# Halo rows of the output projection as four column tiles, positions spread by a matmul, latent query weights in four pieces

## The chip, the cores and the metric

The kernel runs as one program on the 8 cores of one Trainium2 chip. Each core has five engines with their own instruction queues: TensorE (PE in the profile, its weight loads PEld), VectorE (DVE), ScalarE (ACT), GpSimd (POOL) and SyncE (SP). Here GpSimd and SyncE mostly issue copies. The cores come in two dies, 0 to 3 and 4 to 7; they do not talk to each other in this program. The metric is the time of one execution in device microseconds (us), of the slowest core.

## The reference

One residual block on x of 4 sequences x 2048 positions x 2048 features:

```python
h = rmsnorm(x, g_attn_pre)
q_sb, k_sb, v_sb, c_q, c_kv, k_rope = split(h @ w_in)        # 1024, 1024, 1024, 512, 256, 64 columns
o_sb = stick_breaking_attention(q_sb, k_sb, v_sb)            # 8 heads of 128, strictly causal
q  = rmsnorm(c_q, g_cq) @ w_uq                               # 8 heads: 128 plain + 64 rotary
kv = rmsnorm(c_kv, g_ckv) @ w_ukv                            # 8 heads: 128 key + 128 value
q_rope, k_rope = apply_rope(.., cos(pos * inv_freq), sin(pos * inv_freq))
o_mla = mla_attention(q, k, k_rope, v)                       # softmax, causal by chunks of 64
mixed = concat(rmsnorm(o_sb, g_out_sb), rmsnorm(o_mla, g_out_mla))
x = x + rmsnorm(mixed @ w_o, g_attn_post)
h = rmsnorm(x, g_ffn_pre)
u = causal_depthwise_conv(h @ w_up, conv_w, conv_b)          # width 3 over positions
x = x + rmsnorm((gelu(u_gate) * u_val) @ w_down, g_ffn_post) # 5632 inner columns
```

## The kernel before, in words

Two cores share a sequence. Each computes keys and values for all 2048 positions, and queries, outputs and the feed-forward part for its own eight blocks of 128 positions. The convolution looks two positions back, so every own block carries two **halo** positions ahead of it. They are computed along with the own ones as far as the attention's outputs: a slot holds two blocks, CH = 260 = 2 x (2 + 128) columns, and there are four slots. The output projection treats the 16 halo rows (2 for each of 8 blocks) as a ninth row block, number 8.

The order on every engine is written out by hand, with semaphores between the engines. Stages, by the profile's time: projections (`a_pe`, `a_act` and so on, 0 to 196 us), stick-breaking attention (`b_`, to 601), latent attention (`c_`, to 790), a barrier of all engines, output projection with the two norms (`d_`, to 952), up-projection with convolution and gelu (`e_`), down-projection (`f_`).

*Projections.* x comes transposed, as 32 tiles of 512 KB on SyncE's queue. A group of four tiles is 256 positions; ScalarE squares each tile (L407), TensorE sums the squares with a matrix of ones (`group`, L304), ScalarE makes the reciprocal root (L415, L417), VectorE writes the normed xT (`norm`, L528). GpSimd's queue loads the weights in this order: positions 0, wckv (after the fifth x tile), positions 1, wkr, wk, wv. `table` on VectorE turns positions into angles in two halves of 1024 (L508 to L519), ScalarE takes their sine (L421). TensorE starts the projections with ckv (L334, needs wckv), then the rotary key kr (L354, needs wkr), then the first head's keys (unit K 0, L314, needs wk).

After the last x tile is normed GpSimd issues wcq (the latent query weights, 2048 x 512) and wq. TensorE then computes cq slot by slot: four column groups j of 16 matmuls (L385), ScalarE squares each (L483), TensorE sums the squares (L393), ScalarE makes the root (L488, L490), VectorE writes cqnT (L594), and the next slot's group j may overwrite its bank. Between the slots stand *units* of the first head: K 3 and V 6 after slot 0, Q 0 and V 7 after slot 1, Q 1 after slot 2, Q 2 and Q 3 after slot 3 (`first`). The wait ahead of all this is for the whole of wcq, all of ckvnT and the normed x:

```python
        u = 9
        pe.wait_ge(s_wcq, 16)
        pe.wait_ge(s_ckn, 8)
        pe.wait_ge(s_rs, 8)
```

*Output projection.* `oH` gathers the 16 halo columns of both attentions' outputs. For each row block i and each quarter n of the 2048 output columns, `project` runs 8 matmuls per attention (L1243, L1245), the 128 (or 16) rows as stationary operand and 512 columns of `wo` moving, into one of three pairs of PSUM banks. ScalarE scales one half by its norm (`scaled`, L1311), VectorE adds the other (`summed`, L1376). Then, per block: ScalarE the row statistics (`y_stat`, L1318 to L1322), VectorE the post-norm (`y_norm`, L1382, which for the first block waits for the rows `gpost_b` and `gffn_b`, both loaded after the barrier), VectorE `residual` (L1388), ScalarE `x_stat` (L1327 to L1331), VectorE `x_norm` (L1394), TensorE the transposes two blocks later (`turn`, L1259). VectorE's order in step i is y_norm(i-1), summed(i,0), residual(i-1), summed(i,1), x_norm(i-1), summed(i,2), summed(i,3). TensorE may overwrite a pair of banks when VectorE has summed it three quarters earlier:

```python
                b = 2 * (g % 3)
                if g >= 3:
                    pe.wait_ge(s_y, g - 2)
```

The outputs' own norms need sums of squares over all heads. For the halo they come from one matmul per head whose stationary operand is the 16 packed halo columns (`sqhH`, L767 and L1015; `sqmH`, L1015 and L1103).

## Time and profile before

| what | value |
|---|---|
| median of 3 runs | 1877.19 us (1876.93 to 2213.39) |
| profiled execution | 1876.05 us, span of its slowest core 1874.7 us |
| spans of the 8 cores | 1868.8 to 1874.7 us |
| busy, share of the span | TensorE 95%, VectorE 43%, ScalarE 39%, GpSimd 6% |

Stages of the slowest core (busy us of each engine, and the granted TensorE clock as a share of full speed):

| stretch, us | TensorE | VectorE | ScalarE | clock |
|---|---|---|---|---|
| 0 to 50 | 20.80 | 29.30 | 15.55 | 0.90 |
| 50 to 100 | 44.16 | 37.15 | 27.98 | 0.93 |
| 100 to 150 | 46.14 | 34.91 | 18.89 | 0.97 |
| 150 to 200 | 46.04 | 9.17 | 13.84 | 1.00 |
| 792 to 809 | 16.84 | 2.22 | 2.40 | 0.84 |
| 850 to 880 | 29.84 | 19.09 | 19.53 | 1.00 |
| 926 to 940 | 9.71 | 7.94 | 7.79 | 1.00 |
| 940 to 950 | 7.28 | 1.65 | 3.39 | 0.66 |

The highest of the three runs is a disturbed one and isn't compared with. A row of a view reads: time of the start, duration, engine and line, operation, what it writes and from what, count, and in brackets the idle time before it and what ended that.

### The profile page before, as it was taken

What the parts mean: (1) busy time and instruction counts of PE and PEld (TensorE: products, weight loads), DVE (VectorE), ACT (ScalarE), POOL (GpSimd) and SP (SyncE); (2) the same over time, 40 slices, a digit from 0 to 9 for tenths busy, and PEclk for the clock granted to TensorE, in tenths of its full rate; (3) what the DMA queues carried; (4) which work ended last, traced back from release to release, by engine and by line L of the source; (5) the groups of instructions that cost most, each with busy time, mean ns of one, the idle gap of its engine ahead of it and who ended that gap; (6) DMA issues with size and microseconds to landing.
All of it is one profiled execution on the core that took longest, in us unless ns stands there. A gap on an engine that the chain in (4) does not pass through costs nothing.

```text
span 1874.7 us, 36850 instructions; the slowest of 8 cores (1868.8 to 1874.7 us)
## 1 busy us (share of the span) xinstructions
...
## 2 busy tenths in 40 slices
...
GB/s 232 221 61 43 35 14 45 13 46 24 24 32 34 127 58 11 27 135 135 141 85 84 74 69 80 79 69 75 84 69 69 86 94 114 133 79 79 75 151 201
DMA packets 42139, 155.11 MB, mean 83 GB/s; under 512 B 4704, under 2 KB 6112, under 8 KB 39520
## 3 DMA queue, kind: packets, MB, share of 16 engines
...
q8 instruction: 117, 1.92, 0.4%
q14 instruction: 54, 0.44, 0.1%
...
## 4 chain that ended last, share of the span: by engine, by line
PE 89%; DMA 3%; DVE 3%; ACT 2%; issue 2%; SPq 0%; ACTq 0%; DVEq 0%; POOL 0%; POOLq 0%
PE psA L1457 16%; PE psB L1457 16%; PE psA L1606 6%; PE psB L1606 6%; PE psB L750 5%; PE psB L755 4%; PE psB L752 3%; PE psA L1243 2%; PE psA L1245 2%; PE psA L1617 2%; PE psB L1617 2%; PE psA L1085 2%; PE psB L1063 2%; PE psA L1086 2%; PE psB L1070 2%
## 5 line engine op out<-in xcount | busy, mean ns | idle before, releaser
L1457 PE MATMUL psA<-h2T,wu 128*128 128x260 bf16 x2752 | 312.0, 274 | 0.7 <-DVE Y L1495 0.7
L1457 PE MATMUL psB<-h2T,wu 128*128 128x260 bf16 x2752 | 312.0, 274 | 0.0
L1457 PEld LDWEIGHTS psA<-h2T,wu 128*128 128x128 bf16 x2752 | 268.7, 98 | 37.1 <-issue 1.0
L1457 PEld LDWEIGHTS psB<-h2T,wu 128*128 128x128 bf16 x2752 | 268.8, 98 | 36.2
L925 DVE TENSOR_TENSOR Am<-EZ,EC 128x520 bf16<-128x520 f32 (+1 forms) x160 | 107.8, 674 | 195.7 <-ACT EC L887 194.6
L1468 ACT ACTIVATE A<-psB,gp_s 128x1040 f32<-128x1040 f32 x44 | 53.6, 1217 | 255.0 <-PE psB L1457 252.7
L1487 DVE SCALAR_TENSOR_TENSOR A<-psB,gp_s,A 128x1032 f32<-128x1032 f32 x44 | 56.9, 1293 | 187.6 <-ACT A L1468 187.6
L1468 ACT ACTIVATE A<-psA,gp_s 128x1040 f32<-128x1040 f32 x44 | 53.6, 1217 | 214.8 <-PE psA L1457 211.2
L887 ACT ACTIVATE EC<-psA 128x520 f32<-128x520 f32 (+1 forms) x160 | 92.8, 580 | 86.7 <-PE psA L830 86.2
L1606 PE MATMUL psB<-wdp,G 128*128 128x512 bf16 x517 | 118.4, 379 | 0.6
L1606 PE MATMUL psA<-wdp,G 128*128 128x512 bf16 x517 | 118.3, 379 | 0.6
L1487 DVE SCALAR_TENSOR_TENSOR A<-psA,gp_s,A 128x1032 f32<-128x1032 f32 x44 | 56.9, 1293 | 138.3 <-ACT A L1468 138.3
L1118 ACT ACTIVATE Pm<-psA 128x520 bf16<-128x520 f32 (+1 forms) x160 | 89.1, 557 | 65.4 <-PE psA L1086 42.9
L750 PE MATMUL psB<-xT,wk 128*128 128x512 bf16 x426 | 110.5, 378 | 1.2 <-issue 0.2
L872 ACT ACTIVATE EZ<-psA 128x520 f32<-128x520 f32 (+1 forms) x160 | 92.9, 581 | 39.5 <-PE psA L811 18.8
L1625 ACT ACTIVATE junkF<-psA 128x512 bf16<-128x512 f32 x16 | 9.6, 597 | 239.0 <-PE psA L1606 207.8
L755 PE MATMUL psB<-wv,xT 128*128 128x256 bf16 x768 | 99.4, 272 | 0.0
L894 ACT ACTIVATE SP<-EZ 128x520 bf16<-128x520 f32 (+1 forms) x160 | 97.1, 607 | 0.1
L1637 DVE TENSOR_TENSOR y<-psA,gfp_b 128x512 f32<-128x512 f32 x12 | 8.3, 692 | 205.3 <-ACT junkF L1625 205.3
L1606 PEld LDWEIGHTS psB<-wdp,G 128*128 128x128 bf16 x528 | 51.7, 98 | 62.3
L1606 PEld LDWEIGHTS psA<-wdp,G 128*128 128x128 bf16 x528 | 51.6, 98 | 62.1
L1204 POOL DMA_DIRECT2D wu<-wup_p x88 | 46.5, 534 | 751.7 <-PE psB L1457 526.0
...
## 6 DMA issues: line engine op xcount, KB each, us to landing
...
xr<-x_own SPq DMA_DIRECT2D x8, 1024.0 KB, 8.2
x1s<-yv SPq DMA_DIRECT2D x8, 1024.0 KB, 5.8
...
```

The lines of the kernel that those rows point to most:

```text
L750: r = mm(PS(b, 0, 512), wk[:, i, :], xT[:, i, n * 512:(n + 1) * 512], start=(i == 0), stop=(i == 15))
L755: r = mm(PS(b, 256 * (i // 16), 256 * (i // 16) + 256), xT[:, k, t * 128:(t + 1) * 128], wv[:, k, :], start=(k == 0), stop=(k == 15))
L872: act.activation(EZ[t % 3][:, :, lo:CH], psA[:, 0:2, lo:CH], AF.Exp).then_inc(s_ez, 1)
L887: act.activation(EC[:, :, lo:CH], psA[:, 2:4, lo:CH], AF.Exp).then_inc(s_ec, 1)
L894: act.activation(SPt[t % 2][:, :, lo:CH], EZ[t % 3][:, :, lo:CH], AF.Ln, bias=1.0).then_inc(s_spl, 1)
L925: dve.tensor_tensor(Am[i % 2][:, :, lo:CH], EZ[i % 3][:, :, lo:CH], EC[:, :, lo:CH], ALU.mult).then_inc(s_am, 1)
L1118: act.activation(Pm[t % 3][:, :, lo:CH], psA[:, b:b + 2, lo:CH], AF.Exp, scale=SC_ML).then_inc(s_p, 1)
L1457: r = mm(PS(4 * hh + s, 0, CH), wu[i][hh][:, k, :], h2T[:, k, s, 0:CH], start=(k == 0), stop=(k == 15))
L1468: act.activation(A0[hh][:], PST(4 * hh)[:, :, 0:CH], AF.Identity, scale=gp[:, CW2 + col:CW2 + col + 1], bias=gp[:, CB + col:CB + col + 1]) ...
L1487: dve.scalar_tensor_tensor(A1[hh][:], U[:, :, 1:CH - 1], gp[:, CW1 + col:CW1 + col + 1], A0[hh][:, :, 2:CH], ALU.mult, ALU.add).then_inc(s ...
L1606: r = mm(PS(tb, 0, 512), G[:, c, tb * 128:(tb + 1) * 128], wdp[cc][:, q, :], start=(c == 0), stop=(c == NCT - 1))
L1617: r = mm(PS(tb, 0, 512), G[:, c, tb * 128:(tb + 1) * 128], wdp[c // 4][:, c % 4, :], start=(c == 0), stop=(c == NCT - 1))
```

## The change

*Positions.* GpSimd no longer copies the positions to 128 partitions in two halves. One row of 2048 integers is copied to one partition (`posi`), VectorE casts it to fp32 in two halves (`posf`), and TensorE multiplies a column of 128 ones (`oner`) with it, 512 columns at a time, into banks 6 and 7 (`positions`); the first step of `table` reads the PSUM. The first half stands ahead of the x groups on TensorE, the second between the first and the second group.

*wcq.* The host packs it as four pieces of 128 columns, each copied with a semaphore of its own; TensorE waits for piece j ahead of slot 0's group j.

*Halves.* `first` takes the halves of a unit to run. Half of the first unit behind each slot now stands ahead of the slot's sums, the other half behind them.

*Halo rows.* `project_halo` runs the 64 matmuls of block 8 with the quarters innermost: quarter n writes PSUM partitions 32n to 32n + 15 of bank 0 (stick-breaking) or 1 (latent). `scaled_halo` and `summed_halo` evacuate the four strips after the last matmul. Blocks 0 to 7 may write the other two pairs of banks without waiting. For this the halo's scale must stand on all four groups of 32 partitions, so `sqhH` and `sqmH` are now zeroed tiles of four times 32 columns that hold the 16 halo columns four times, and the sums of squares come out on 128 partitions.

The semaphore of the third norm row joins that of the other two.

GpSimd's queue from its first copies on, in `a_pool`: posi is the row of positions, tmpi the copied halves. Before:

```order
L265 DMA tmpi<-pos_ctx 128x1024
L269 DMA wckv_53<-wckv_p 128x2x2048 [waits xa_loaded4]
L265 DMA tmpi<-pos_ctx 128x1024 [waits table_step]
L272 DMA wkr_52<-wkr_p 128x2048
L273 DMA wk_48<-wk_p 128x2048
L275 DMA wv_49<-wv_p 128x2x2048 [waits x_normed]
L278 DMA wcq_84<-wcq_p 128x4x2048 [waits x_normed,x_summed]
```

The same queue after:

```order
L271 MEMSET oner 1x128
L272 DMA posi<-pos_ctx 1x16x128
L274 DMA wckv_53<-wckv_p 128x2x2048 [waits xa_loaded4]
L275 DMA wkr_52<-wkr_p 128x2048
L276 DMA wk_48<-wk_p 128x2048
L278 DMA wv_49<-wv_p 128x2x2048 [waits x_normed]
L282 DMA wcq_87<-wcq_p 128x2048 [waits x_normed,x_summed]
L282 DMA wcq_87<-wcq_p 128x2048 x3
```

The copy between wckv and wkr is gone, and with it its wait for VectorE's table; wcq is four copies in its old place.

TensorE at slot 0 of the latent queries (xO is the own part of the normed x, sqk the squares). Before:

```order
L385 MATMUL psA<-xO_44,wcq_84 128x260 [waits wcq_loaded,ckv_normed,x_rsqrt,own_selected]
L385 MATMUL psA<-xO_44,wcq_84 128x260 x63
L393 MATMUL psB<-sqk_76,cbf_s 128x260 [waits cq_squared,ckv_ln]
L393 MATMUL psB<-sqk_76,cbf_s 128x260 x3
L314 MATMUL psB<-xT_43,wk_48 128x512 [waits first_head_evac,wk_loaded]
L314 MATMUL psB<-xT_43,wk_48 128x512 x15
```

The same place after:

```order
L404 MATMUL psA<-xO_44,wcq_87 128x260 [waits ckv_normed,x_rsqrt,own_selected,wcq_loaded0]
L404 MATMUL psA<-xO_44,wcq_87 128x260 x15
L404 MATMUL psA<-xO_44,wcq_87 128x260 [waits wcq_loaded1]
...
L404 MATMUL psA<-xO_44,wcq_87 128x260 [waits wcq_loaded3]
...
L321 MATMUL psB<-xT_43,wk_48 128x512 [waits first_head_evac,wk_loaded]
L321 MATMUL psB<-xT_43,wk_48 128x512 x7
L413 MATMUL psB<-sqk_79,cbf_s 128x260 [waits cq_squared,ckv_ln]
L413 MATMUL psB<-sqk_79,cbf_s 128x260 x3
L321 MATMUL psB<-xT_43,wk_48 128x512 [waits wk_loaded]
```

Eight of K 3's sixteen matmuls moved ahead of the sums, and each group of the slot waits for its own piece.

TensorE at the start of the output projection. Before:

```order
L1243 MATMUL psA<-wo_1861,oH_12801 16x512 [waits phase_barrier,o_halo_packed,wo_loaded]
L1243 MATMUL psA<-wo_1861,oH_12801 16x512 x7
L1245 MATMUL psA<-wo_1861,oH_12801 16x512 x8
L1243 MATMUL psA<-wo_1861,oH_12801 16x512 x8
...
L1243 MATMUL psA<-wo_1861,oH_12801 16x512 [waits o_summed]
...
L1243 MATMUL psA<-wo_1861,oT_sb_1849 128x512 [waits o_summed]
```

The same place after:

```order
L1272 MATMUL psA<-wo_1900,oH_12857 16x512 [waits phase_barrier,o_halo_packed,wo_loaded]
L1272 MATMUL psA<-wo_1900,oH_12857 16x512 x63
L1284 MATMUL psA<-wo_1900,oT_sb_1889 128x512 x8
L1286 MATMUL psA<-wo_1900,oT_ml_1914 128x512 x8
L1284 MATMUL psB<-wo_1900,oT_sb_1889 128x512 x8
L1286 MATMUL psB<-wo_1900,oT_ml_1914 128x512 x8
L1284 MATMUL psA<-wo_1900,oT_sb_1889 128x512 [waits o_summed]
```

All 64 halo matmuls stand in one run without a wait, and block 0's first wait for VectorE comes at its third quarter.

The diff, cut:

```diff
 def a_pool():
-    def positions(i):
-        pool.dma_start(out=tmpi[:], in_=bass.AP(pos_ctx, i * 1024, [[0, 128], [1, 1024]])).then_inc(s_pos, 16)
-
-    positions(0)
+    pool.memset(oner[:], 1.0).then_inc(s_cset, 1)
+    pool.dma_start(out=posi[:], in_=pos_ctx.ap()).then_inc(s_pos, 16)
     pool.wait_ge(s_xa[4], 16)
     pool.dma_start(out=wckv[:], in_=wckv_d.ap(), max_dma_last_dim=8192).then_inc(s_wckv, 16)
-    pool.wait_ge(s_tab, 1)
-    positions(1)
...
-    pool.dma_start(out=wcq[:], in_=wcq_d.ap(), max_dma_last_dim=8192).then_inc(s_wcq, 16)
+    for j in range(4):
+        pool.dma_start(out=wcq[:, j, :, :], in_=wcq_d.ap()[j], max_dma_last_dim=8192).then_inc(s_wcq[j], 16)
 def a_pe():
+    def positions(i):
+        pe.wait_ge(s_posf, i + 1)
+        if i > 0:
+            pe.wait_ge(s_ds, 1)
+        for q in range(2):
+            r = mm(PS(6 + q, 0, 512), oner[:], posf[:, (2 * i + q) * 512:(2 * i + q + 1) * 512], start=True, stop=True)
+        r.then_inc(s_posb, 1)
+
+    pe.wait_ge(s_cset, 5)
+    positions(0)
     pe.wait_ge(s_cbf, 16)
     group(0)
+    positions(1)
     group(1)
...
-    pe.wait_ge(s_wcq, 16)
     pe.wait_ge(s_ckn, 8)
...
             if s > 0:
                 pe.wait_ge(s_cqn, 4 * (s - 1) + j + 1)
+            else:
+                pe.wait_ge(s_wcq[j], 16)
...
+        first(u, (0,))
         pe.wait_ge(s_cqs, 4 * (s + 1))
...
         r.then_inc(s_cql, 1)
-        for _ in F0_CQ[s]:
+        first(u, (1,))
+        u += 1
+        for _ in F0_CQ[s][1:]:
             first(u)
             u += 1
 def a_dve():
+    dve.wait_ge(s_pos, 16)
+    for i in range(2):
+        dve.tensor_copy(posf[:, i * 1024:(i + 1) * 1024], posi[:, i * 1024:(i + 1) * 1024]).then_inc(s_posf, 1)
 def d_pe():
+    def project_halo():
+        for g in range(2):
+            for f in range(8):
+                for n in range(4):
+                    r = mm(PS(g, 0, 512, 32 * n, 32 * n + 16), oH[:, g, f, :], wo[:, 8 * g + f, n * 512:(n + 1) * 512],
+                           start=(f == 0), stop=(f == 7))
+        r.then_inc(s_om2, 4)
...
-            if g >= 3:
+            if g >= 6:
                 pe.wait_ge(s_y, g - 2)
 def d_act():
+    def scaled_halo():
+        act.wait_ge(s_om2, 4)
+        for n in range(4):
+            q0, q1 = 32 * n, 32 * n + 16
+            act.activation(tp[0][q0:q1, :], PS(0, 0, 512, q0, q1), AF.Identity, scale=rso[q0:q1, 0, 8:9]).then_inc(s_tp, 1)
 def d_dve():
+    def summed_halo():
+        for n in range(4):
+            q0, q1 = 32 * n, 32 * n + 16
+            dve.wait_ge(s_tp, n + 1)
+            dve.scalar_tensor_tensor(yv[0][0:16, n * 512:(n + 1) * 512], PS(1, 0, 512, q0, q1), rso[q0:q1, 1, 8:9],
+                                     tp[0][q0:q1, :], ALU.mult, ALU.add).then_inc(s_y, 1)
 def unit_mm(u, i):     # the same in munit_mm and behind c_pe's loop
-    r = mm(PS(b, 16, 18, 0, 16), sqhH[:].rearrange("p a b -> p (a b)"), cbf[:, ONES, 0:2], start=True, stop=True)
+    r = mm(PS(b, 16, 18), sqhH[:].rearrange("p a b -> p (a b)"), cbf[:, ONES, 0:2], start=True, stop=True)
 def b_dve():           # the same in c_dve
-    dve.tensor_copy(sqhH[:], sqh[:].rearrange("p s (e c) -> p (s e) c", c=HC)[:, :, 0:2]).then_inc(s_oqh, 1)
+    dve.tensor_copy(packed_halo(sqhH), every_quadrant(sqh)).then_inc(s_oqh, 1)
```

## Rows read from the trace of the kernel before

**Rows 1.** The chain of waits, 0 to 200 us: start, duration, what.

```profile
122.48 18.60 DMA wcq<-wcq_p
```

**Rows 2.** The timeline, 0 to 60 us.

```profile
12.25 0.81 DVE L508 TENSOR_SCALAR tang<-tmpi,gp_s 128x1024 f32<-128x1024 int32 x1 [12.25 <-DMA tmpi<-pos_ctx]
...
20.14 0.70 POOL L269 DMA_DIRECT2D wckv<-wckv_p  x1 [17.79 <-DMA xa<-x_p]
...
36.10 8.87 PE L334 MATMUL psA<-xT,wckv 128*128 128x512 bf16 x31 [10.03 <-DMA wckv<-wckv_p]
...
40.20 0.81 DVE L508 TENSOR_SCALAR tang<-tmpi,gp_s 128x1024 f32<-128x1024 int32 x1 [6.41 <-DMA tmpi<-pos_ctx]
...
45.57 3.61 PE L354 MATMUL psB<-xT,wkr 128*128 128x512 bf16 x16 [0.61 <-DMA wkr<-wkr_p]
...
50.65 3.61 PE L314 MATMUL psB<-xT,wk 128*128 128x512 bf16 x16 [1.03 <-DMA wk<-wk_p]
...
56.15 0.60 PE L304 MATMUL psA<-sq,cbf_s 128*128 128x256 bf16 x4 [1.89 <-ACT sq L407]
```

**Rows 3.** VectorE's waits, 812 to 925 us: us in total, times, longest.

```profile
DVE yv L1382 <- ACT rsA L1322: 23.4, 8, 2.9
```

**Rows 4.** The timeline, 862 to 881 us.

```profile
865.42 2.35 DVE L1394 SCALAR_TENSOR_TENSOR xnb<-yv,rsA,gffn_b 128x2048 bf16<-128x2048 f32 x1 [2.29 <-ACT rsA L1331]
...
880.18 2.35 DVE L1394 SCALAR_TENSOR_TENSOR xnb<-yv,rsA,gffn_b 128x2048 bf16<-128x2048 f32 x1 [2.29 <-ACT rsA L1331]
```

**Rows 5.** The timeline, 924 to 962 us.

```profile
941.47 1.01 PE L1259 MATMUL psB<-cbf_s,xnb 128*128 128x128 bf16 x8 [5.42 <-DVE xnb L1394]
```

**Rows 6.** The timeline, 117 to 180 us.

```profile
117.93 1.02 PE L369 MATMUL psB<-krt,pairsum_s 128*128 128x512 f32 x2
...
138.39 1.41 DVE L583 SCALAR_TENSOR_TENSOR ckvnT<-psA,gp_s,rbk 128x512 bf16<-128x512 f32 x2
...
141.53 8.92 PE L385 MATMUL psA<-xO,wcq 128*128 128x260 bf16 x64 [3.06 <-DMA wcq<-wcq_p]
...
172.28 7.26 PE L385 MATMUL psA<-xO,wcq 128*128 128x260 bf16 x64
```

**Rows 7.** Stretches: us, busy PE, PEld, DVE, ACT, POOL, clock, DMA, GB/s.

```profile
141.50:145.20 3.70, 3.67 (x20) 2.73 (x21) 3.70 (x2) 0.39 (x1) 0.00 (x0) 0.59 0.27 53
```

**Rows 8.** TensorE's waits, 140 to 196 us: us in total, times, longest.

```profile
PE psB L393 <- ACT sqk L483: 3.0, 4, 0.7
...
PE psA L385 <- DVE cqnT L594: 0.2, 1, 0.2
```

**Rows 9.** The timeline, 783 to 830 us.

```profile
791.22 0.44 SPq L1208 DMA_DIRECT2D gffn_b<-grow  x1
...
791.59 3.57 PE L1243 MATMUL psA<-wo,oH 128*16 128x512 bf16 x8 [1.22 <-DVE oH L1363]
...
797.96 1.89 PE L1243 MATMUL psA<-wo,oH 128*16 128x512 bf16 x8
...
808.63 0.68 ACT L1311 ACTIVATE tp<-psA,rso 16x512 f32<-16x512 f32 x1 [2.78 <-PE psA L1245]
808.64 1.67 PE L1243 MATMUL psA<-wo,oT_sb 128*128 128x512 bf16 x7 [0.16 <-issue]
809.41 0.74 DVE L1376 SCALAR_TENSOR_TENSOR yv<-psA,rso,tp 16x512 f32<-16x512 f32 x1 [2.71 <-ACT tp L1311]
...
813.03 2.34 DVE L1382 SCALAR_TENSOR_TENSOR yv<-yv,rsA,gpost_b 16x2048 f32<-16x2048 f32 x1 [2.88 <-ACT rsA L1322]
```

**Rows 10.** TensorE's timeline, 635 to 636 us.

```profile
635.08 0.34 PE L1014 MATMUL psB<-cbf_s,sqm 128*128 128x2 bf16 x8
635.35 0.17 PE L1015 MATMUL psB<-cbf_s,sqmH 128*16 128x2 bf16 x1
635.46 0.23 PE L1085 MATMUL psA<-qn,kn 128*128 128x130 bf16 x1
```

**Rows 11.** Copies issued from 783 to 960 us: count, KB each, median us to landing.

```profile
gffn_b<-grow SPq DMA_DIRECT2D x1, 1024.0 KB, 15.0
```

More of the change, by code:

```diff
@@ L236, in build_program @@
     AR.release(*[f"xa{i}" for i in range(NXB)], "sq0", "sq1", "sq2", "sq3")
-    wcq = AR.alloc("wcq", [128, 16, 512], BF16)
+    wcq = AR.alloc("wcq", [128, 4, 16, 128], BF16)
     wq = AR.alloc("wq", [128, 16, 128], BF16)
@@ L383, in a_pe @@
                     pe.wait_ge(s_cqn, 4 * (s - 1) + j + 1)
+                else:
+                    pe.wait_ge(s_wcq[j], 16)
                 for k in range(16):
-                    r = mm(PS(j, 0, CH), wcq[:, k, j * 128:(j + 1) * 128], xO[:, s, k, 0:CH], start=(k == 0), stop=(k == 15))
+                    r = mm(PS(j, 0, CH), wcq[:, j, k, :], xO[:, s, k, 0:CH], start=(k == 0), stop=(k == 15))
                 r.then_inc(s_cq, 1)
+            first(u, (0,))
             pe.wait_ge(s_cqs, 4 * (s + 1))
@@ L705, in build_program, with packed_halo, every_quadrant @@
     s_oqh = sem("osb_halo_packed")
+    def packed_halo(tile):
+        return bass.AP(tile, 0, [[128, 128], [32, 4], [2, 8], [1, 2]])
+    def every_quadrant(tile):
+        return bass.AP(tile, 0, [[4 * CH, 128], [0, 4], [HC, 8], [1, 2]])
     def b_pool():
+        pool.memset(sqhH[:], 0.0).then_inc(s_cset, 1)
         for h in range(8):
@@ L1263, in d_pe @@
         pe.wait_ge(s_wo, 64)
-        for i in range(9):
+        project_halo()
+        for i in range(1, 9):
             project(i)
```

101 lines of the change are left out of this document (55 added, 46 removed).

## The prediction

> **What bounds the kernel now.** The engine table was read first: TensorE is busy 95% of the span, no other engine half of it, so only a place where TensorE stands still, or where work leaves it, can give time. I then followed the chain of waits and each engine's waits through the two stages that the change edits: the projections (0 to 196 us) and the output projection (790 to 950 us).
>
> In the projections the chain runs over the load of wcq, from its issue at 122.48 to 141.1 us [rows 1], and before that TensorE waits for three weights in a row: 10.03 us for wckv, 0.61 for wkr, 1.03 for wk [rows 2]. They are copies of one GpSimd queue and end those waits in its order, at 36.10, 45.57 and 50.65; the second positions copy, queued between wckv and wkr, ends VectorE's wait at 40.20 [rows 2]. It therefore holds wkr and wk back by about 40.2 - 36.1 = 4.1 us.
>
> In the output projection TensorE looks like the bound, busy 29.84 of the 30 us from 850 to 880 (the table of stages above), but it isn't what ends the stage. After 812 us VectorE waits for ScalarE's statistics (23.4 us in eight waits before the post-norm [rows 3], 2.29 more before each pre-norm [rows 4]), and no wait of its list names a matmul. Its order y_norm, summed, residual, summed, x_norm, summed, summed is a ring with ScalarE: x_norm starts at 865.42 and again at 880.18, a period of 14.76 us per block [rows 4], and the last one ends a 5.42 us TensorE wait at 941.47 [rows 5]. What moves the start of this ring moves the end of the stage; what only frees TensorE doesn't.
>
> **The change part by part.** The sum is made against the profiled execution, 1876.05 us with a span of 1874.7; it is 1.1 under the median of 1877.19, to which I apply the differences.
>
> *Positions.* Two copies of 512 KB, one row repeated over 128 partitions, become one row of 8 KB. Added: two casts of one partition on VectorE, four fp32 matmuls on TensorE, and a first table step that reads PSUM. The casts aren't in the trace; the table's first step, as long per partition, takes 0.81 us [rows 2], and I take that for each. An fp32 matmul of 512 columns is two records and 1.02 us warm [rows 6], so at most 2 us at half the clock; two of them are under 4 us. The first copy landed only at 12.25 us, where the table began [rows 2]; a row of 8 KB should be in some 6 us earlier, and the table begins near 10, 2 us earlier. The second pair stands between two groups of x sums, ahead of the wckv wait of 10 us, which hides it; without that cover it costs up to 4 us. What leaves: 512 KB ahead of the x tiles and 512 KB ahead of wkr. wckv is issued at 20.14, when the fifth x tile lands [rows 2]: about four copies of 512 KB since 12.25, 2 us each, so one fewer in the queue is worth 2 us. Afterwards wckv lands near 34, wkr 5.4 later (the 9.5 from 36.10 to 45.57 less 4.1) and wk 5 behind that, at 44.5, while TensorE, with 9 us of ckv and 3.6 of kr ahead, arrives there at 47. The two later waits go (1.6) and the first ends 2 us sooner: 3.6, of which I take 3.5. Bounds: 1.6 if the x tiles don't come earlier, 5.5 if wckv gains 4. The second table, which now begins when VectorE's norms end and not at 40.20, ends near 42, ahead of ScalarE's sine, so nothing is late behind it.
>
> *wcq in four pieces.* GpSimd issues four copies for one, at the 0.70 us of wckv's issue [rows 2] each, so wq, queued behind them, is issued some 2 us later; it lands around 145 and is first wanted near 167. The pieces cover the same 18.60 us [rows 1], so one each 4 to 5 us: the first near 128, the last near 141, and TensorE takes 1.8 us for a piece. What is late next is ckvnT: its second half ends at 138.39 + 1.41 = 139.80 [rows 6], so the first matmul starts at 139.85 instead of 141.53, 1.7 us. The 64 matmuls behind the present 3.06 us gap take 8.92 us, against 7.26 for the same 64 at 172.28 [rows 6], and the granted clock stands at 0.59 there [rows 7], that is mostly at 1.2 GHz after that standstill. The gap becomes 1.4 us; after the gap of 1.89 us at 56.15 four matmuls of 256 columns took 0.60 [rows 2], the rate of the full clock, so I expect the 1.66 back as well: 3.3 (bounds 1.6 with the clock still falling, and 3.3).
>
> *Halves.* The sums wait 0.74 us for ScalarE's last square, four times, 3.0 in all [rows 8]. Half of the next unit now stands in front. K 3 (eight of 512 columns, 1.7 us) and Q 0 and Q 2 (eight of 260, 0.88 us) cover it. But every half delays the sums, and with them Ln, Exp and cqnT. In slot 2 only half of Q 1 is left behind the sums, and TensorE already waits 0.2 us there for cqnT [rows 8]: the way from the sums to the next matmul is the same, and the sums start 0.88 - 0.74 = 0.14 later, so slot 2 loses 0.14. 3 x 0.74 - 0.14 = 2.1. Bounds: -0.6 (all four like slot 2) and 3.0.
>
> *Halo projection.* 64 matmuls with 16 stationary columns run one behind the other from 791.59 to 808.64, 17.05 us [rows 9]; the first 16 of them need 6.4 us (to 797.96), the later ones (808.64 - 797.96) / 48 = 0.22 each. They become 16 rounds of four, each in its own strip of 32 columns. The trace shows no two matmuls side by side, so the price is bounded: 16 rounds at the slow pitch, 6.4 us, if the four overlap; 17 us if they don't. I take the first, since each writes its own partitions and nothing else in the rows is shared: eight matmuls of two columns with their weight loads pass from 635.08 to 635.35 [rows 10], so issue alone would hold four to 0.14. The Trainium skill, "TensorE: Matmul & The Clock Gate", section "Measured speedup vs the span model", has 2.38 times for three such strips; by it, as an estimate, the halo would take 17.05 / 2.38 = 7.2 us, no run here has shown it yet, and the sum below would stay as it is.
>
> With overlap TensorE is done at 798.0 instead of 808.64, 10.6 us. That isn't the gain. The four results now come together: ScalarE 4 x 0.68 and VectorE 0.74 behind the last [rows 9] give the halo's sum at 802.0, and the row statistics take another 2.9 (from 809.41 + 0.74 to 813.03 now), to 804.9. y_norm also waits for both norm rows, and the second lands 15.0 us after its issue [rows 11] at 791.22 [rows 9], at 806.2, now hidden behind the long projection. The ring starts at 806.3 instead of 813.03: 6.7 us. TensorE, which may run three groups into the next block, then waits for VectorE some 1 us at the fourth group and 1 us at the first transposes; that costs nothing further, as the ring is the bound. Bounds: 8.1 if the norm rows land 1.4 us sooner, -1.9 if nothing overlaps.
>
> *The rest.* The halo's sums of squares get 128 stationary columns instead of 16, 16 times; at most the 0.11 us between such a matmul and its successor [rows 10], 1.8 in all, at least nothing; VectorE copies 64 elements instead of 16, 0.05 us, which the attention loop's slack hides but for the last (0.05). I take nothing. The one semaphore for the third norm row is already past its count when it is asked for.
>
> Sum: 3.5 + 3.3 + 2.1 + 6.7 = 15.6 us; everything between and behind waits on events, so it shifts. The profiled execution would be 1860.5 and the median 1861.6; I give 1861.
>
> **Rivals.** *Front unmoved* (17%): x tiles and weights fill the DMA queues at their own rate, and the new matmuls delay the second group, so that wckv lands where it did and at most part of the 3.5 comes: 1863.5 to 1865. For it: ckv's wait is 10 us, six times those behind the positions copy. Against: the copy's 4.2 us of queue are in the rows.
>
> *No overlap* (10%): the strips run one after another, so the change does not do what it says. The projection still takes 17 us, and its results are evacuated all at the end rather than one by one, 1.9 us later than the 809.41 + 0.74 now. The ring starts 1.9 us late: 1877.2 - 8.9 + 1.9 = 1870.2.
>
> *A drain at every strip* (3%), the one that ends slower: if a matmul must leave the array before one in another strip enters, each costs its whole length of 0.38 us (seven take 1.67 at 0.215 a step [rows 9]) instead of the 0.22 pitch: 64 x 0.38 plus 4 us of slow clock is 28 us, 11 more than now, and 1.9 for the evacuation: 1877.2 - 8.9 + 13.1 = 1881. It decides from a mean pitch of (17.05 + 8.9 - 1.9) / 64 = 0.376 us on, so it has to cost all of it. The Trainium skill, "TensorEngine Tiling (Array Packing)", section "Key Properties", says that changing the tiling mode drains the engine and changing only the tile does not; no row here shows either, and by that rule this rival would be out.
>
> **How the numbers follow.** The forecast has 70% and 1861; its own parts reach from 1855.5 (all upper bounds: 5.5 + 3.3 + 3.0 + 8.1 + 1.8 = 21.7) to about 1866. The range for 8 in 10 runs from 1855 to 1870, with the first two rivals inside and the drain outside. About 2% (37.5 us) is what a measurement of this kernel can tell from no change; no case reaches it on either side: 96% within, 2% on each side.
>
> **What would show it.** In the changed kernel: the halo's 64 matmuls within about 7 us, in groups of four; the first y_norm 15.4 us after the barrier, ending a wait that names a DMA, and x_norm still 14.7 us apart; the first ckv matmul near 34 us and no wait at wk; the first cq matmul right behind ckvnT with a clock near 1; no wait at the cq sums but about 1 us at the start of slot 3. I am wrong if the ring's period grows because ScalarE or VectorE meets new waits, if the norm rows land later than 806.2, or if the positions row lands late enough to hold the first norm.

## The result and the profile after

The changed kernel takes 1858.82 us (median of four runs, 1858.41 to 1859.02) against 1876.93 us for the kernel before on the same chip: 0.9901 of it (95% interval 0.9888 to 0.9915), 18.1 us less. Disturbed runs, such as one of 2213.39 us of the kernel before, are left out of all the times and ratios below. The forecast was 1861 in a range of 1855 to 1870. By the limit of 2% the two kernels count as the same; the interval excludes 1.

One profiled execution of each kernel, read at the same events on all eight cores, shows where the time came from. The first three columns, the barrier and the span are moments in us from the start, the others durations between events; each is the median of eight cores, except the last column, the longest span of a core. The projections end with ScalarE's last copy ahead of the attention. The barrier is read at the issue of the first copy behind it. "Ring" is the time from the first y_norm to the last x_norm (in e8_rows_cover_tail and e12_warm to the first half of it). The rows of the experiments are for the next section.

| kernel | first ckv matmul | wcq issued | first cq matmul | from there to the end of the projections | attention, to the barrier | barrier | barrier to first y_norm | ring | last x_norm to the end | span | longest span |
|---|---|---|---|---|---|---|---|---|---|---|---|
| before | 35.1 | 121.5 | 140.5 | 54.0 | 594.5 | 788.8 | 21.6 | 125.8 | 936.4 | 1872.8 | 1874.7 |
| after | 32.8 | 117.1 | 134.9 | 49.6 | 594.1 | 778.6 | 14.5 | 126.2 | 936.4 | 1856.1 | 1858.0 |
| e1_split_rows | 32.9 | 117.2 | 134.9 | 49.6 | 594.1 | 778.9 | 14.0 | 126.2 | 936.5 | 1855.5 | 1855.9 |
| e2_same_strip | 33.1 | 116.8 | 134.6 | 49.6 | 594.2 | 779.0 | 21.2 | 126.2 | 936.6 | 1863.0 | 1864.1 |
| e3_halo_only | 35.4 | 120.8 | 140.1 | 54.0 | 594.1 | 787.9 | 14.0 | 126.6 | 936.9 | 1865.7 | 1867.8 |
| e4_no_halves | 33.3 | 117.1 | 134.9 | 52.3 | 594.4 | 782.1 | 14.4 | 126.2 | 936.2 | 1858.9 | 1862.3 |
| e5_wcq_whole | 33.3 | 116.8 | 136.2 | 51.3 | 594.8 | 782.2 | 14.3 | 126.2 | 936.2 | 1859.2 | 1862.8 |
| e6_pos_dma | 36.2 | 123.1 | 140.9 | 49.6 | 594.0 | 784.3 | 14.3 | 126.6 | 936.5 | 1861.5 | 1863.8 |
| e8_rows_cover_tail | 33.2 | 117.7 | 135.4 | 48.8 | 594.7 | 778.8 | 12.6 | 126.2 | 935.8 | 1853.7 | 1855.3 |
| e9_less_pe | 32.7 | 116.9 | 134.7 | 49.6 | 594.1 | 779.0 | 14.3 | 126.2 | 936.3 | 1856.2 | 1857.7 |
| e10_pos_halo | 32.4 | 116.2 | 135.3 | 54.0 | 594.8 | 783.9 | 14.1 | 126.2 | 936.2 | 1860.6 | 1862.4 |
| e11_norm_first | 35.0 | 123.0 | 140.8 | 49.6 | 594.1 | 785.1 | 14.1 | 126.2 | 936.3 | 1861.8 | 1863.8 |
| e12_warm | 33.1 | 117.2 | 134.9 | 48.8 | 594.6 | 778.2 | 11.4 | 126.2 | 935.2 | 1851.5 | 1852.8 |

Of the 16.7 us between the spans of the first two rows the front gave 4.4 (to the issue of wcq), the way from there to the first cq matmul 1.2, the cq slots 4.4, the attention 0.4 and the output projection 6.7 (7.1 ahead of the ring, 0.4 lost in it). These are differences of medians and add up to 17.1.

**The front.** The timeline of the changed kernel from 0 to 60 us, core 3 (start, duration, engine, line, operation, in brackets the idle time before and what ended it), which answers to [rows 2]:

```profile
6.59 1.28 DVE L585 CAST posf<-posi 1x1024 f32<-1x1024 int32 x2 [6.59 <-DMA posi<-pos_ctx]
...
7.42 3.75 PE L353 MATMUL psB<-posf,oner 1*128 1x512 f32 x4 [7.42 <-DVE posf L585]
...
11.29 1.34 DVE L529 TENSOR_SCALAR tang<-psB,gp_s 128x1024 f32<-128x1024 f32 x1 [3.41 <-PE psB L353]
...
16.68 0.42 ACT L439 ACTIVATE rsb<-rsb 128x256 f32<-128x256 f32 x1
...
17.40 0.73 POOL L274 DMA_DIRECT2D wckv<-wckv_p  x1 [15.03 <-DMA xa<-x_p]
...
20.54 12.75 DVE L550 SCALAR_TENSOR_TENSOR xT<-xa,gp_s,rsb 128x256 bf16<-128x256 f32 x32
...
33.44 9.84 PE L341 MATMUL psA<-xT,wckv 128*128 128x512 bf16 x32 [9.66 <-DVE xT L550]
...
43.12 3.62 PE L372 MATMUL psB<-xT,wkr 128*128 128x512 bf16 x16
...
47.00 3.62 PE L321 MATMUL psB<-xT,wk 128*128 128x512 bf16 x16
```

wckv is issued at 17.40 us instead of 20.14 (median of the cores 16.6 instead of 19.4), and the waits at wkr and wk are gone, as forecast. But the wait of the first ckv matmul now ends with VectorE's norm and not with the landing of wckv: the norm could start at 17.1, when ScalarE's root is done, and starts at 20.54, when the first half of the table is through. The two are close: wckv landed 0.2 to 1.3 us before that matmul on the eight cores, at 32.0 us in the median, against 34.9 before.

**The cq slots.** The timeline of core 3 from 117 to 190 us and the stretch behind the first cq matmul (columns as in [rows 7]); they answer to [rows 6] and [rows 7]:

```profile
134.19 1.41 DVE L608 SCALAR_TENSOR_TENSOR ckvnT<-psA,gp_s,rbk 128x512 bf16<-128x512 f32 x2
...
136.06 7.25 PE L404 MATMUL psA<-xO,wcq 128*128 128x260 bf16 x64 [1.79 <-DVE ckvnT L608]
...
150.54 7.26 PE L404 MATMUL psA<-xO,wcq 128*128 128x260 bf16 x64
...
163.35 7.26 PE L404 MATMUL psA<-xO,wcq 128*128 128x260 bf16 x64
...
173.88 7.25 PE L404 MATMUL psA<-xO,wcq 128*128 128x260 bf16 x64 [1.04 <-DVE cqnT L619]
```

```profile
136.10:139.80 3.70, 3.70 (x34) 3.27 (x35) 3.60 (x4) 0.39 (x1) 0.00 (x0) 1.00 0.35 70
```

TensorE waits for ckvnT, 1.79 us instead of 3.06 for the load, and the clock is 1.00 where it was 0.59. No wait at the sums is left; the one at slot 3 has grown from 0.2 [rows 8] to 1.04 us.

**The output projection.** The timeline of core 3 from 780 to 925 us, which answers to [rows 9] and, in its last three rows, to [rows 4] and [rows 5]:

```profile
780.53 4.92 PE L1272 MATMUL psA<-wo,oH 128*16 128x512 bf16 x64 [1.18 <-DVE oH L1409]
785.38 1.90 PE L1284 MATMUL psA<-wo,oT_sb 128*128 128x512 bf16 x8
785.56 2.79 ACT L1351 ACTIVATE tp<-psA,rso 16x512 f32<-16x512 f32 x4 [5.11 <-PE psA L1272]
786.34 3.08 DVE L1417 SCALAR_TENSOR_TENSOR yv<-psA,rso,tp 16x512 f32<-16x512 f32 x4 [6.11 <-ACT tp L1351]
...
795.42 2.34 DVE L1435 SCALAR_TENSOR_TENSOR yv<-yv,rsA,gpost_b 16x2048 f32<-16x2048 f32 x1 [6.00 <-DMA gffn_b<-grow]
...
862.70 2.35 DVE L1447 SCALAR_TENSOR_TENSOR xnb<-yv,rsA,gffn_b 128x2048 bf16<-128x2048 f32 x1 [2.29 <-ACT rsA L1378]
...
877.75 2.35 DVE L1447 SCALAR_TENSOR_TENSOR xnb<-yv,rsA,gffn_b 128x2048 bf16<-128x2048 f32 x1 [2.29 <-ACT rsA L1378]
...
924.26 1.01 PE L1300 MATMUL psB<-cbf_s,xnb 128*128 128x128 bf16 x8 [5.42 <-DVE xnb L1447]
```

On this core the 64 matmuls take 4.85 us (to 785.38), and y_norm waits for the second norm row, which lands 15.1 us after its issue, as before [rows 11]. The ring's blocks take 14.4 to 14.8 us, as before, but for the one shown with 15.05 (877.75 - 862.70); that is most of the 0.4 us which the ring lost, and why that block is longer isn't known. The same wait of 5.42 us ends the stage. The other cores differ in the halo. On core 1 the same two rows and two stretches from the halo's start on are:

```profile
778.69 6.45 PE L1272 MATMUL psA<-wo,oH 128*16 128x512 bf16 x64 [1.18 <-DVE oH L1409]
...
791.99 2.34 DVE L1435 SCALAR_TENSOR_TENSOR yv<-yv,rsA,gpost_b 16x2048 f32<-16x2048 f32 x1 [2.88 <-ACT rsA L1369]
```

```profile
778.60:781.10 2.50, 2.41 (x24) 0.93 (x28) 0.00 (x0) 0.02 (x1) 0.92 (x2) 0.50 0.87 305
781.10:783.60 2.50, 2.50 (x28) 0.95 (x24) 0.00 (x0) 0.00 (x0) 0.00 (x0) 0.50 1.03 351
```

Up to the next matmul, the 64 take 6.4 to 6.7 us on six cores, with the clock at 0.50 for the first 5 us, and 4.8 to 4.9 on cores 3 and 5. On every core they start in 16 groups of four, the four within 0.02 us. On four cores (0, 3, 5, 7) y_norm ends a wait for the norm row, on the other four one for the statistics.

### The profile page after: what moved, and what is told of

It is laid out like the page before. It is cut to its first block, busy times and chain, and to the rows that moved or that the text cites. A ratio compares the mean times of both kernels' runs of the same rounds, so it can differ in the third digit from the quotient of the medians.

```text
span 1858.0 us, 36997 instructions; the slowest of 8 cores (1853.9 to 1858.0 us)
## 1 busy us (share of the span) xinstructions
PE 1786.1 (96%) x13760; PEld 1288.1 (69%) x13760; DVE 806.9 (43%) x1136; ACT 727.9 (39%) x1241; POOL 108.7 (6%) x208
## 4 chain that ended last, share of the span: by engine, by line
PE 85%; DVE 5%; ACT 4%; issue 4%; DMA 1%; DVEq 0%; ACTq 0%; POOL 0%; SPq 0%; POOLq 0%
PE psB L1512 16%; PE psA L1512 16%; PE psA L1660 6%; PE psB L1660 6%; PE psB L780 5%; PE psB L785 4%; PE psB L782 2%; PE psB L1671 2%; PE psA L1671 2%; PE psB L1095 2%; PE psA L1117 2%; PE psB L1102 2%; PE psA L1118 2%; PE psA L341 2%; PE psA L838 2%
## 5 line engine op out<-in xcount | busy, mean ns | idle before, releaser
L1512 PEld LDWEIGHTS psA<-h2T,wu 128*128 128x128 bf16 x2752 | 268.8, 98 | 36.2
L1512 PEld LDWEIGHTS psB<-h2T,wu 128*128 128x128 bf16 x2752 | 268.8, 98 | 36.2
L780 PE MATMUL psB<-xT,wk 128*128 128x512 bf16 x448 | 116.0, 378 | 1.5 <-DVE kT L807 1.5
```

The costliest lines, as they stand in the source:

```text
L780: r = mm(PS(b, 0, 512), wk[:, i, :], xT[:, i, n * 512:(n + 1) * 512], start=(i == 0), stop=(i == 15))
L1512: r = mm(PS(4 * hh + s, 0, CH), wu[i][hh][:, k, :], h2T[:, k, s, 0:CH], start=(k == 0), stop=(k == 15))
```

## The experiments

The ratio of each run is to the kernel before on the same chip, with a 95% interval; to compare runs of different chips, the ratio is used. The intervals of e1, e4, e5, e6, e8, e9 and e12 overlap that of the changed kernel, so for these the ratios alone don't tell a run from it, and the events of the profiled executions carry the reading. (e1 and so on are the first letters of the rows in the table above.) The span of the median core, which every execution has, varies less: it is 1856.1 to 1857.2 us for the changed kernel, 1855.4 to 1856.1 for e1, 1858.2 to 1859.4 for e4, 1858.2 to 1859.8 for e5, 1860.2 to 1861.5 for e6, 1852.7 to 1853.7 for e8, 1855.8 to 1856.2 for e9 and 1850.5 to 1852.0 for e12, each over all its executions, on several chips.

**The halo's part alone.** The kernel before with the column strips and the packed squares; positions, weights and cq slots as before.

> The kernel before with the halo's part of the change alone (four column strips, with the packed halo squares in four quadrants); positions, latent query weights and the order of the cq slots stay as before. Theory (the parts add): from the barrier to the end it takes 6.5 us less, as in the changed kernel, and everything ahead of the barrier is as before: 1877.1 - 6.5 = 1870.6 us. Rival 1 (the quadrant squares are worth something in the attention): the barrier itself is 1.4 us sooner and the time 1869.2. Rival 2 (the halo's gain came from the state in which the changed front leaves the machine): less than 5 us, above 1872.

Measured: 1869.09 us, 0.9965 (0.9952 to 0.9978). From the barrier to the end of the span it takes 6.2 us less than before in the table's medians (1865.7 - 787.9 against 1872.8 - 788.8), near the 6.5 of the theory, so that part works alone. The barrier is also 0.9 us sooner, between the theory and its first rival; 0.4 of it is in the attention. That difference can't be put down to the quadrant squares: before, four cores needed 595.1 to 595.6 us there and four 593.6 to 593.9, and in the run with strips in a row, which has the quadrant squares, three cores again need 595.8. Whatever the squares are worth is hidden in that spread between cores; the forecast took nothing for them.

**The strips one behind the other.**

```diff
-            for g in range(2):
-                for f in range(8):
-                    for n in range(4):
+            for n in range(4):
+                for g in range(2):
+                    for f in range(8):
```

> The changed kernel with the halo's 64 matmuls in another order: all 16 of one strip of columns, then the next strip, so that neighbours share a strip. Theory (the gain is the overlap of neighbours in different strips): the 64 take about 17 us again instead of 4.9, their end is at 797.6 on core 3's clock, the statistics of the four sums come 6.8 us behind it as now, the ring starts at 804.4 instead of 795.4, and the time is 9.0 us longer, 1867.8 us. Rival (the gain is from evacuating the four strips together, or the two banks, whatever the order): the 64 stay under 7 us and the time is 1858.8 us.

Measured: 1865.89 us, 0.9949 (0.9931 to 0.9966): 9.0 us above the changed kernel by the ratios, 6.9 by the spans. The timeline of core 3:

```profile
778.45 14.21 PE L1272 MATMUL psA<-wo,oH 128*16 128x512 bf16 x64 [1.14 <-DVE oH L1409]
```

The same 64 matmuls with the same evacuation take 12.7 to 14.4 us on the eight cores, and the first y_norm comes 6.7 us later. So the gain needs neighbours in different strips; the rival falls. The theory's 17 us were too many, and so were 9.0 us at y_norm, and the starts of the single matmuls in the trace show why. In the kernel before no two of them start together (0.215 us apart at least). Here, on every core, 12 of the 64 start within 0.05 us of the one ahead, four at each of the three changes of strip: even there matmuls of different strips run in pairs, and 12 steps of 0.22 to 0.43 us are saved.

**The norm rows under semaphores of their own.**

```diff
+        sp.dma_start(out=xr[0][0:16, :], in_=x_halo.ap()).then_inc(s_xr[0], 16)
-        sp.dma_start(out=gpost_b[:], ...).then_inc(s_gb2, 16)
+        sp.dma_start(out=gpost_b[:], ...).then_inc(s_hf, 16)
...
             if i == 1:
-                dve.wait_ge(s_gb2, 32)
+                dve.wait_ge(s_hf, 32)
...
+            if i == 1:
+                dve.wait_ge(s_gb2, 16)
             if i >= 1:
                 x_norm(i - 1)
```

> The changed kernel, but with each norm row under a semaphore of its own and the halo's x rows loaded first: the first y_norm waits for the post-norm row alone, the first x_norm for the FFN-norm row. Theory (the ring of VectorE and ScalarE sets the end of the output projection, and its start hangs on the landing of the second norm row): the first y_norm starts when its statistics are ready, 3.2 us sooner (792.2 instead of 795.42 on core 3), the last x_norm 3.2 us sooner, and the time is 1855.6 us (1855 to 1857). Rival (TensorE's matmuls set the end, the start of the ring doesn't matter): the first y_norm is sooner, the last x_norm isn't, 1858.8 us.

Measured: 1857.48 us, 0.9902 (0.9885 to 0.992), no difference from the changed kernel by this measure; the median span is 0.6 us shorter, the longest 2.1. No y_norm waits for a norm row any more, and all come 12.55 to 14.08 us after the barrier. The expectation was read from core 3 of one profile, which has a fast halo and a late row at once; on the median core the row cost 0.5 us (14.5 - 14.0 from the barrier). Where y_norm is sooner, the last x_norm is as much sooner (the ring's column stays at 126.2), so the theory keeps its mechanism and loses its size. As a test of the ring against TensorE this run is weak; the next one is the test.

**Less work for TensorE in the ring.** One of 16 matmuls of each group is left out.

```diff
-                for f in range(8):
-                    r = mm(PS(b + 1, 0, 512, 0, m), lhs(1, f, tb), ..., stop=(f == 7))
+                for f in range(7):
+                    r = mm(PS(b + 1, 0, 512, 0, m), lhs(1, f, tb), ..., stop=(f == 6))
```

> The changed kernel with one of the 16 matmuls left out of each group of the eight 128-row blocks of the output projection (the last head of the latent half; the sums lack it). This takes 4 x 0.21 = 0.85 us of TensorE out of each block. Theory (the ring of VectorE and ScalarE sets the pace of 14.76 us per block, TensorE's unbroken row of matmuls there only fits it): x_norm stays 14.76 apart, TensorE shows idle time, and the time is within 0.5 us of 1858.8. Rival (TensorE sets the pace): the period is 13.9 us, the stage is 8 x 0.85 = 6.8 us shorter, and the time is 1852 us.

Measured: 1858.55 us, 0.9909 (0.9894 to 0.9925). The stretch from 850 to 880 us of the changed kernel, and the same of this one, core 3:

```profile
850.00:880.00 30.00, 30.00 (x165) 14.62 (x163) 19.27 (x15) 18.72 (x32) 0.00 (x0) 1.00 0.41 141
```

```profile
850.00:880.00 30.00, 28.51 (x155) 13.45 (x154) 19.11 (x15) 18.74 (x33) 0.00 (x0) 1.00 0.40 141
```

TensorE loses 1.49 us of work in two blocks, stands idle for as long, and the ring takes 126.2 us as in the changed kernel. TensorE, busy to the last hundredth in the first row, is not what sets the pace there. This rival is out.

**The positions, undone and alone.** First the changed kernel with the two copies of before:

```diff
-        pool.dma_start(out=posi[:], in_=pos_ctx.ap()).then_inc(s_pos, 16)
+        pool.dma_start(out=tmpi[:], in_=bass.AP(pos_ctx, 0, [[0, 128], [1, 1024]])).then_inc(s_pos, 16)
         pool.wait_ge(s_xa[4], 16)
         pool.dma_start(out=wckv[:], ...)
+        pool.wait_ge(s_tab, 1)
+        pool.dma_start(out=tmpi[:], in_=bass.AP(pos_ctx, 1024, [[0, 128], [1, 1024]])).then_inc(s_pos, 16)
         pool.dma_start(out=wkr[:], ...)
```

> The changed kernel with the positions as before: two transfers that copy a row to all partitions, each on the software queue ahead of weights, and no matmul. Theory (those two transfers held up wckv, wkr and wk, and the whole front moves with them): the first ckv matmul 2.3 us later, the first K unit 3.8, the issue of the latent query weights 4.4, the barrier 4.4 later than in the changed kernel, and the time 1863.2 us. Rival (the front is set by VectorE's norm behind the table, so that the weights' landing doesn't matter): 1858.8 us, within 1 us.

Measured: 1864.41 us, 0.9928 (0.9904 to 0.9952), 5.1 us above the changed kernel by the ratios. The waits at the weights are back (timeline of core 3):

```profile
20.06 0.70 POOL L276 DMA_DIRECT2D wckv<-wckv_p  x1 [17.71 <-DMA xa<-x_p]
...
36.06 9.24 PE L343 MATMUL psA<-xT,wckv 128*128 128x512 bf16 x32 [9.05 <-DMA wckv<-wckv_p]
...
45.82 3.61 PE L363 MATMUL psB<-xT,wkr 128*128 128x512 bf16 x16 [0.52 <-DMA wkr<-wkr_p]
...
52.10 3.61 PE L323 MATMUL psB<-xT,wk 128*128 128x512 bf16 x16 [2.24 <-DMA wk<-wk_p]
```

The issue of wcq is 6.0 us later than in the changed kernel, more than the 4.4 expected, and the whole of it arrives at the barrier but 0.3. Then the run with the halo's part and the positions, whose weights and slots are as before:

> The kernel before with two parts of the change, the halo's and the positions by matmul; the latent query weights in one piece and the cq slots as before. Against the run with the halo's part alone (0.9965 of before, 1870.5 us) this adds the positions. Theory (the front moves as a whole and passes its time on through the landing of the latent query weights, whose transfer starts that much sooner): the issue of these weights 4 to 6 us sooner than with the copies, the first cq matmul as much, still behind a wait for the landing with a low clock, and the time 1864.5 to 1866.5 us. Rival (the transfer lands no sooner because VectorE's selection or other loads hold it, or the wait behind it grows): the first cq matmul under 2 us sooner, 1869 us or more.

Measured: 1865.08 us, 0.9951 (0.9931 to 0.997), 4.0 us less than with the halo's part alone on another chip (2.6 by the ratios, 5.1 by the spans). On the scale of the expectation the ratio is 1867.9 us, between theory and rival, and its interval reaches into both. The spans of the median core, 1860.2 to 1860.9 us over four executions against 1864.6 to 1866.3 over six, and the events decide for the theory. The issue of wcq and the first cq matmul are 4.6 and 4.8 us sooner, and on all cores TensorE still waits for the load and then runs 8.7 to 8.9 us. So the copies were worth 4.4 to 6.0 us at the issue of wcq, over three pairs of kernels, and they pass on.

**Norm ahead of the table.**

```diff
-        table(0)
         norm(0)
         norm(1)
+        table(0)
         table(1)
...
         group(0)
-        positions(1)
         group(1)
+        positions(1)
```

> The changed kernel with the first two norms of x ahead of the first half of the position table on VectorE (the second positions matmul behind the second sums). Theory (in the changed kernel the first ckv matmul waits for VectorE's norm, which stands behind the table, but the landing of wckv is nearly level with it): norm starts at 17.1 instead of 20.5 us, ends at 31.3 instead of 33.3, and the first ckv matmul then waits for wckv, 0.5 us sooner than now; the time is within 0.7 us of 1858.8. Rival (the table alone holds the front): the first ckv matmul 2 us sooner and the time 1856.8.

Measured: 1866.1 us, 0.9951 (0.9931 to 0.997): worse than the changed kernel, against both. The timeline of core 3:

```profile
23.64 6.42 DVE L550 SCALAR_TENSOR_TENSOR xT<-xa,gp_s,rsb 128x256 bf16<-128x256 f32 x16 [0.23 <-ACT rsb L439]
29.98 1.34 DVE L529 TENSOR_SCALAR tang<-psB,gp_s 128x1024 f32<-128x1024 f32 x1
...
31.46 3.75 PE L353 MATMUL psB<-posf,oner 1*128 1x512 f32 x4 [9.01 <-DVE tang L529]
...
35.14 9.82 PE L341 MATMUL psA<-xT,wckv 128*128 128x512 bf16 x32
...
51.08 0.68 DVE L602 TENSOR_TENSOR krt<-psB,CS 128x512 f32<-128x512 f32 x1
```

The norm ends at 30.1 us, sooner than expected. But the second positions matmul needs the banks that the table reads, so on TensorE's queue it now waits 9.01 us and holds the first ckv matmul until 35.14; and the table, moved back, holds krt until 51.08 (46.91 in the changed kernel). That the norm alone holds the front was therefore not shown: whatever order VectorE takes, the two halves of the table are there to be done before krt. What a spare pair of banks for the second positions matmul would give was not tried.

**The latent query weights in one piece again.**

```diff
-        for j in range(4):
-            pool.dma_start(out=wcq[:, j, :, :], in_=wcq_d.ap()[j], ...).then_inc(s_wcq[j], 16)
+        pool.dma_start(out=wcq[:], in_=wcq_d.ap(), ...).then_inc(s_wcq[0], 16)
```

> The changed kernel with the latent query weights in one piece again. Theory (the wait for the landing cost both its own time and the clock): issued at 117.1 us (median of the cores) it lands 18.6 us later, at 135.7; the first cq matmul starts 1.2 us later than now with an idle stretch of 3.0 us before it, the granted clock behind it is near 0.6 as in the kernel before, and the first slot's 64 matmuls take 8.9 us instead of 7.25: 1.2 + 1.7 = 2.9 us, 1861.7 us. Rival 1 (the wait costs its own time only, the clock stays): 1860.0 us. Rival 2 (the earlier front has hidden the landing): 1858.8 us.

Measured: 1863.13 us, 0.9921 (0.9904 to 0.9938). The first cq matmul comes 1.3 us later and the slots take 1.7 us more (3.8 us by the ratios): both parts of the theory, and both rivals are out. Inside this one run the cores are their own control. First core 0, where the load came in time, then core 1, each with its timeline:

```profile
133.64 7.25 PE L402 MATMUL psA<-xO,wcq 128*128 128x260 bf16 x64 [1.68 <-DVE ckvnT L606]
```

```profile
136.79 8.92 PE L402 MATMUL psA<-xO,wcq 128*128 128x260 bf16 x64 [2.53 <-DMA wcq<-wcq_p]
```

**The halves undone.**

```diff
-            first(u, (0,))
             pe.wait_ge(s_cqs, 4 * (s + 1))
...
             r.then_inc(s_cql, 1)
-            first(u, (1,))
-            u += 1
-            for _ in F0_CQ[s][1:]:
+            for _ in F0_CQ[s]:
```

> The changed kernel with the halves undone: the cq sums are again formed right behind the cq matmuls, and the whole first unit after them. Theory (a half unit covers the wait for ScalarE's squares, in all slots but slot 2, whose successor then waits for cqnT): the wait of 0.9 us at the sums is back in slots 0, 1 and 3, slot 2 has it at the sums instead of at the next slot, from the first cq matmul to the end of the projections it takes 52.3 us instead of 49.6, and the time is 2.7 us longer, 1861.5 us. Rival (what the halves save at the sums is waited for later, at the next slot or at the start of the attention): no difference, 1858.8 us.

Measured: 1863.24 us, 0.9923 (0.9906 to 0.994), and 52.3 us from the first cq matmul on, as the theory said. TensorE's waits of core 4 from 134 to 196 us (us in total, times, longest):

```profile
PE psB L412 <- ACT sqk L502: 3.0, 4, 0.7
...
PE psA L404 <- DVE cqnT L616: 0.2, 1, 0.2
```

The time grows by more than the 2.7 us, 4.1 by the ratios. In the profiled execution the first slot took 8.66 and 8.59 us on cores 2 and 4, behind the same 1.79 us wait that left it at 7.25 on the other six; core 4 has the longest span. The slowest core sets the time, and such a core costs 1.4 us more. Whether the same happened in the other executions isn't shown; their longest spans are alike (1862.0 to 1862.4).

**Two versions that go further.** The first adds to the split norm rows another order of the units and a last x_norm in halves:

```diff
-    F0_CQ = [[("K", 3), ("V", 6)], [("Q", 0), ("V", 7)], [("Q", 1)], [("Q", 2), ("Q", 3)]]
+    F0_CQ = [[("K", 3), ("V", 6)], [("Q", 0), ("Q", 1)], [("V", 7)], [("Q", 2), ("Q", 3)]]
```

> The changed kernel with three more edits: the norm rows under semaphores of their own (as in the run that split them, 1.1 us), the units of the cq slots in the order K3 V6 / Q0 Q1 / V7 / Q2 Q3, so that slot 2 has half a V unit (1.8 us) instead of half a Q unit (1.05 us) behind its sums, and the last x_norm in two halves with TensorE turning the first half while VectorE does the second. Theory: the wait of 1.04 us at slot 3 falls to about 0.2 (0.8 us), the last transposes start 1.1 us sooner (1 us), with the rows 1858.8 - 1.1 - 0.8 - 1.0 = 1855.9 us. Rival (slot 3's wait is ScalarE's chain whatever covers it, and the last ups wait for the evacuation of the second half, as long as before): 1857.7 us.

Measured: 1856.17 us, 0.9885 (0.9867 to 0.9902). The slots take 48.8 us (49.6), and TensorE's waits of core 3 from 134 to 186 us show why:

```profile
PE psA L404 <- DVE cqnT L619: 0.2, 1, 0.2
```

The halved x_norm gives 0.6 us of the 1.0 expected, and y_norm is sooner by 1.9 where 1.1 was counted on, since six cores had a halo of 4.8 to 5.2 us in this profile. Then the same kernel with 16 idle matmuls on TensorE around the barrier:

```diff
+        warm(11)
         pe.wait_ge(s_omh, 8)
...
         mm(PS(7, 16, 18), sqmH[:]..., start=True, stop=True).then_inc(s_mu, 1)
+        warm(2)
...
+        warm(3)
         pe.wait_ge(s_oh, 2)
```

> The kernel with split norm rows, slot cover and halved last norm (1856.2 us), and 16 matmuls of 512 columns more that compute nothing of use, in TensorE's idle time between the last weighted sum of the attention and the halo's projection (11 ahead of the last sums of squares, 2 behind them, 3 behind the barrier). Theory (the halo's 64 matmuls take 6.5 us on most cores because the granted clock is 0.5 there, after about 4 us with little work): the clock stays at 1.00, the 64 take 3.5 to 4 us, the first y_norm comes 2.5 to 3 us sooner unless the post-norm row lands later than that, and the time is 1853.4 us (1853 to 1855). Rival (the low clock there doesn't hang on the idle time before it, or the added matmuls hold up the barrier): no sooner, 1856.2 us or more.

Measured: 1854.7 us, 0.9891 (0.9874 to 0.9908). The stretches of core 0 from the end of the attention on, and the halo in its timeline:

```profile
776.50:779.80 3.30, 2.61 (x20) 1.04 (x19) 1.66 (x8) 1.35 (x4) 0.00 (x0) 1.00 0.00 0
779.80:782.40 2.60, 2.60 (x43) 1.07 (x45) 0.00 (x0) 0.22 (x1) 1.05 (x2) 1.00 0.24 63
```

```profile
780.38 3.63 PE L1278 MATMUL psA<-wo,oH 128*16 128x512 bf16 x64
```

With the clock at 1.00 the 64 matmuls take 3.56 to 3.79 us on all eight cores, and y_norm comes 11.4 us after the barrier on each. The theory of the clock holds. Against the run without the idle matmuls y_norm is 1.2 us sooner on the median and not 2.5 to 3, since six cores of that run had a short halo, so only a part of the 2.2 us between the median spans is the halo's. The intervals of the two ratios, and that of the changed kernel, overlap. The spans of the median core don't: those of all four executions of either version lie below all four of the changed kernel, by 2.4 us at least, though on other chips.

## Why the prediction was right, and where its steps missed

The total of 15.6 us stands against 16.7 in the spans and 18.1 in the times. That it comes so near is in part luck: the misses below go both ways. Step by step:

- **Positions, 3.5 forecast, 4.4 measured** (4.6 and 6.0 by the other two pairs). The size is inside the bounds (1.6 to 5.5), the mechanism is half right. wkr and wk no longer wait, and wckv is issued 2.8 us sooner. wckv lands 2.9 us sooner where 2 were counted, but that landing isn't what starts ckv: VectorE's norm does, at 33.44 (2.3 sooner in the median), behind a table that begins at 11.29 and not near 10, because the two casts and the first pair of fp32 matmuls take from 6.59 to 11.2 and the first table step 1.34 us instead of 0.81. I asked what the transfers gain and not who would be late next on VectorE.
- **Four pieces, 3.3 forecast, 2.9 measured**: 1.2 of waiting and 1.7 of the clock. The second figure is as forecast; the first is less, since the wait for ckvnT is 1.79 us and not 1.4. Beside e10_pos_halo, which has the front but one piece, the first cq matmul is 0.4 us sooner though wcq is issued 0.9 later: 1.3 again.
- **Halves, 2.1 forecast, 2.7 measured.** Between the starts of its slots core 3 after needs 14.48, 12.81, 10.53 and 11.98 us. Core 6 of before, the one with a full clock behind a 1.68 us wait, needs 15.41, 13.70, 10.53 and 12.88. That is 0.9 in each of slots 0, 1 and 3 where I counted the 0.74 of the wait, and nothing in slot 2 where I counted a loss of 0.14. The mechanism, the 1 us at slot 3 included, is as forecast.
- **The output projection, 6.7 forecast, 6.7 measured.** That the sizes agree is in part luck: the 6.7 are 7.1 us ahead of the ring less 0.4 lost in it, and that loss wasn't forecast. The mechanism holds in the main: the halo takes 6.4 to 6.7 us on six cores, the norm row ends the wait of y_norm on four, and e9_less_pe and e2_same_strip show the two claims under it: the ring sets the pace, and the strips must differ. Two things were missed. The row binds only half the cores; on the others the statistics come 13.9 us after the barrier, about as late. And the 6.4 us are the price of a low clock, not of the overlap itself: at the full clock it is 3.56. The Trainium skill, "TensorE: Matmul & The Clock Gate", section "Measured speedup vs the span model", has 2.38 for three strips and so 7.2 us by my estimate; these runs show 14.2 to 14.4 us against 6.4 to 6.7 where the clock stands at 0.50 for the first 5 us, and at the full one 16 rounds of 0.22 us each, as much as one matmul [rows 9].
- **The rest, 0 forecast, 0.4 measured** in the attention, by cores that vary as much within a kernel.

- **The range.** The upper end of "its own parts", about 1866, doesn't come out of the bounds given: the lowest are 1.6 + 1.6 - 0.6 - 1.9 = 0.7 us or 1876.5, and with the halo at 6.7 they are 9.3 us or 1867.9. The second rival's 1870.2 lies just above the 1870 that is said to include it.

The rivals: the front moved (e10_pos_halo), the strips overlap (e2_same_strip), and with 64 matmuls in 3.56 us there is no drain between them (e12_warm).

## What to carry to other kernels

Before a load is made sooner, look up which engine ends the same wait next, in that engine's own order: here the norm behind the table took over the load's wait, and moving it ahead held up two other engines. A wait costs its length and, where the clock falls behind it, more. And read a term on all cores: the 3.2 us that one core showed for the norm row were 0.5 on the median.

## What the runs showed of the chip

- Matmuls of 16 stationary columns in four different strips of 32 run side by side: 64 of them with 512 columns took 3.56 us at clock 1.00. At like clocks they took 4.8 to 4.9 us against 12.7 to 13.3 one strip after the other (0.50 for about 3 us), and 6.4 to 6.7 against 14.2 to 14.4 (0.50 for 5 us).
- The clock behind a short standstill isn't certain. Over all 13 kernels, behind 74 waits of 1.7 to 1.9 us the 64 matmuls of the first cq slot took 7.25 us on 70 cores and 8.6 to 8.7 on four; behind 28 waits of 2.4 to 4.6 us they took 8.5 us or more on every core; of the two waits between, one of 2.23 us left them at 7.25 and one of 2.12 gave 8.92.
- The clock also decided the same 64 halo matmuls: 6.4 to 6.7 us where it stood at 0.50 for 5 us, 4.8 to 4.9 where it rose after about 2.6, and 3.6 to 3.8 where idle matmuls had filled the standstill.
- The second norm row, 1 MB behind another, landed between 10.3 and 15.5 us after its issue on the cores of one execution of the changed kernel.
